# Gathering the tokens of eight experts at a time, with 512 moving columns, in a mixture-of-experts trunk

## The chip, the cores and the metric

The kernel runs on one core of one Trainium2 chip. The metric is the device time of one execution in microseconds (us); the times of several executions are given by their median.

## The reference

Two decoder layers over 256 tokens of width 1024. Layer 0 mixes tokens by causal pooling, layer 1 by dilated attention. Each layer ends in a mixture of 64 experts, of which every token uses 8, and one shared expert. Every half layer is modulated by a shift, a scale and a gate from a condition vector. Cut to the part around the change:

```python
hf = x * (1.0 + sc2) + sh2                       # 256 x 1024
scores = sigmoid(hf @ w_router)                  # 256 x 64, top 8 of 64 experts for each token
for each expert e, with the tokens that chose it:
    gu = hf[tokens] @ w_exp_gu[e]                # 1024 -> 512
    y  = (silu(gu[:, :256]) * gu[:, 256:]) @ w_exp_down[e]     # 256 -> 1024
    routed[tokens] += top_w[tokens, e] * y
y = routed + shared_expert(hf)
x = layer_norm(ALPHA * x + (1.0 + g2) * y)
```

All weights are f32: 2 MB + 1 MB for one expert, 192 MB for the experts of one layer, read from HBM once per layer.

## The kernel before

Each of the five engines has its own hand-ordered program; semaphores tie them. Nothing is scheduled by a planner: the order on an engine is the order of the lines. `moe(L)` exists once for PE (TensorE, L1223), DVE (VectorE, L997) and ACT (ScalarE, L691); SP issues the weight transfers (L455).

Each expert gets 64 slots for its tokens. DVE compares each token's slot number with 0..63 (L993) and so makes a 0/1 *slot matrix* `Pm`, tokens by slots, for four experts (a quad, 4 x 64 = 256 slots) at a time. PE *gathers* by multiplying: `gather(b, f)` (L1251) writes the tokens' values of two of the eight 128-wide slices of the width into PSUM bank 7, with the token values `hfs` as stationary operand (a high and a low part, in fp32r) and 256 columns of `Pm` as moving operand. That is 2 slices x 2 parts x 2 token tiles = 8 matmuls; four such gathers fill `XgT` for one quad. DVE copies the even ones out of PSUM (L1018), ACT the odd ones (L726). `Pm` and `XgT` have two buffers each, by quads.

The expert loop (PE: L1292) works on pairs of experts, four pairs in one pass of the loop's body, eight passes a layer. For a pair, PE does in this order: the up projection (L1307, 32 matmul instructions, two experts side by side in halves of the array), the scatter of the pair before (L1266, 8 fp32r matmuls of 512 columns), one gather for the next quad (L1256, 8 matmuls of 256), two transposes of the hidden values (L1319), two of the slot matrix (L1321), two small products for the slot weights (L1323), a second gather for the next quad, which waits until DVE has copied the first one out of the bank, and the down projection (L1335, 16 instructions). After every second pair DVE builds the slot matrix of the quad after the next.

SP waits for PE's up (L482) or down projection (L485) of a pair and then fills that pair's two weight slots with the experts four later (L484, L487).

Before the loop PE projects the shared expert (L1238), gathers the first quad into four banks (L1274), transposes the shared hidden values (L1280), waits for ACT to copy them (L713) and projects them down (L1286); then comes the first pair. The slot matrices of the first two quads are made by then (L1003).

## Time and profile before

| | us |
|---|---|
| median of 3 runs | 1605.59 |
| lowest and highest of them | 1604.74, 1610.23 |
| the profiled execution, as timed | 1609.87 |
| its span, first to last instruction | 1608.1 |

| engine | busy us | share of the span | instructions |
|---|---|---|---|
| PE, matmuls | 1493.8 | 93% | 8434 |
| PE, weight loads | 876.0 | 54% | 8434 |
| DVE | 495.8 | 31% | 991 |
| ACT | 397.1 | 25% | 629 |
| POOL | 98.0 | 6% | 77 |

Busy times are sums over instructions as the profile models them; matmuls are pipelined, so a busy PE need not be at its best. In the lines of the timeline, the first number is the start in us from the start of the span, the second the time from the first start to the last end of a merged run of instructions, and "xN" how many they are. Starts are recorded; ends of matmuls are modelled. In brackets stands how long the engine was idle before and what it waited for. The pace of a run of matmuls is therefore read from starts alone: the start of the next group less the start of this one, over the count. The two expert loops run from 187 to 684 us and from 1092 to 1589 us of the span.

### The profile page before, as it was taken

To read this page: it belongs to the slowest core of one execution; us is meant where nothing else is said; L and a number is where in the kernel's file an instruction comes from. 1 tells how busy PE (TensorE), PEld (TensorE's weight loads), DVE (VectorE), ACT (ScalarE), POOL (GpSimd) and SP (SyncE) were. 2 spreads that over 40 slices of the span, in tenths; PEclk is the share of its full clock that TensorE was granted. 3 is DMA by queue.
4 is the path that set the end of the run, shared out by engine and by line. 5 is a ranking of instruction groups with operands and counts; after the bars stand their busy time and mean duration, and the time that the engine had idled before them with its cause. 6 is when DMAs were issued, how large, how long until landed. Compare 5 with 4: busy or idle time off the path is not lost.

```text
span 1608.1 us, 21115 instructions
## 1 busy us (share of the span) xinstructions
PE 1493.8 (93%) x8434; PEld 876.0 (54%) x8434; DVE 495.8 (31%) x991; ACT 397.1 (25%) x629; POOL 98.0 (6%) x77
## 2 busy tenths in 40 slices
PE   4998999999999999959999997889999999999995
PEld 1454445445454454449899995754545445454452
DVE  2125122222222222254545545441222222222224
ACT  1023111111111111233555555231111111111112
POOL 0003031000000000051000000032000000000001
PEclk7998999999999999979999997879999999999997
DMA  9786799999999999555353543467999999999990
GB/s 379 316 364 263 288 409 424 409 404 417 401 408 401 417 405 404 222 235 204 133 205 118 200 185 127 150 260 284 422 424 398 408 408 406 413 401 410 408 380 26
DMA packets 50037, 520.14 MB, mean 323 GB/s; under 512 B 5753, under 2 KB 6009, under 8 KB 7881
## 3 DMA queue, kind: packets, MB, share of 16 engines
q1 hardware_dynamic: 48584, 514.73, 78.9%
q0 software_dynamic: 1408, 4.79, 0.9%
q8 instruction: 32, 0.52, 0.1%
q14 instruction: 13, 0.10, 0.0%
HBM read 518.44 MB, written 1.05 MB: 323 GB/s over the span
## 4 chain that ended last, share of the span: by engine, by line
PE 87%; DVE 7%; ACT 2%; DMA 2%; issue 1%; SPq 0%; DVEq 0%; ACTq 0%
PE psum L1307 27%; PE psum L1335 14%; PE psum L1256 9%; PE psum L1266 8%; PE psum L1354 5%; PE psum L1355 4%; PE psum L1356 4%; DVE slots_of_tokens L1018 3%; PE psum L1153 2%; DMA weights<-in_ada_w 2%; PE psum L1184 2%; PE psum L1238 2%; PE psum L1214 2%; PE psum L1417 1%; PE psum L1430 1%
## 5 line engine op out<-in xcount | busy, mean ns | idle before, releaser
L1307 PE MATMUL psum<-weights,slots_of_tokens 128*64 128x512 f32 x2048 | 450.4, 592 | 0.0
L1307 PEld LDWEIGHTS psum<-weights,slots_of_tokens 128*64 128x64 f32 x2048 | 146.7, 137 | 292.9 <-issue 292.9
L1335 PE MATMUL psum<-weights,hidden_T 128*64 128x512 f32 x1024 | 233.8, 598 | 0.0
L1029 DVE SCALAR_TENSOR_TENSOR slot_rows<-psum,slot_weight,slot_rows 128x512 fp32r<-128x512 f32 x128 | 96.1, 751 | 275.6 <-ACT slot_rows L730 275.6
L1256 PE MATMUL psum<-slot_matrix,h_parts 128*128 128x256 f32 x1088 | 157.4, 288 | 15.5 <-DVE slots_of_tokens L1018 14.6
L1256 PEld LDWEIGHTS psum<-slot_matrix,h_parts 128*128 128x128 f32 x1088 | 142.0, 189 | 27.3 <-DVE slots_of_tokens L1018 20.1
L1266 PE MATMUL psum<-slot_rows,slots_T 128*128 128x512 f32 x528 | 140.6, 408 | 3.7 <-DVE slot_rows L1029 3.7
L1015 DVE TENSOR_TENSOR hidden<-gate,psum 128x256 f32<-128x256 f32 x64 | 27.0, 422 | 371.0 <-ACT gate L721 371.0
L1266 PEld LDWEIGHTS psum<-slot_rows,slots_T 128*128 128x128 f32 x528 | 94.2, 188 | 75.1 <-issue 57.3
L1335 PEld LDWEIGHTS psum<-weights,hidden_T 128*64 128x64 f32 x1024 | 67.7, 136 | 118.4 <-issue 109.7
L721 ACT ACTIVATE gate<-psum 128x256 f32<-128x256 f32 x64 | 24.6, 385 | 411.6 <-PE psum L1307 411.6
L730 ACT ACTIVATE slot_rows<-psum,slot_weight 128x512 fp32r<-128x512 f32 x128 | 87.9, 687 | 148.6 <-PE psum L1335 148.6
L1354 PE MATMUL psum<-h_transposed_high,slice_parts 128*128 128x256 f32 x384 | 110.2, 287 | 5.2 <-DVE slice_parts L408 3.3
L408 DVE TENSOR_TENSOR slice_parts<-weights,slice_parts 128x2048 fp32r<-128x2048 f32 x38 | 88.9, 2345 | 69.2 <-ACT slice_parts L745 69.2
L1355 PE MATMUL psum<-h_transposed_low,slice_parts 128*128 128x256 f32 x384 | 108.6, 283 | 0.0
L1356 PE MATMUL psum<-h_transposed_high,slice_parts 128*128 128x256 f32 x384 | 108.6, 283 | 0.0
L1018 DVE COPY slots_of_tokens<-psum 128x512 f32<-128x512 f32 x64 | 44.3, 692 | 137.9 <-PE psum L1256 137.9
L745 ACT CAST slice_parts<-weights 128x2048 fp32r<-128x2048 f32 x40 | 75.8, 1894 | 12.3 <-PE psum L1356 12.2
L1354 PEld LDWEIGHTS psum<-h_transposed_high,slice_parts 128*128 128x128 f32 x384 | 73.6, 192 | 8.5 <-issue 7.6
L1354 PE MATMUL psum<-slice_parts,h_transposed_high 128*128 128x256 f32 x256 | 74.0, 289 | 2.0 <-ACT h_transposed_high L767 2.0
L723 ACT COPY hidden_T<-psum 128x256 f32<-128x256 f32 x64 | 23.8, 372 | 202.5 <-PE psum L1323 202.5
L1355 PEld LDWEIGHTS psum<-h_transposed_low,slice_parts 128*128 128x128 f32 x384 | 73.7, 192 | 0.0
(179 smaller groups left out, 1496.5 us busy)
## 6 DMA issues: line engine op xcount, KB each, us to landing
weights<-in_exp_w_gu SPq DMA_DIRECT2D x128, 2048.0 KB, 12.7
weights<-in_exp_w_down SPq DMA_DIRECT2D x128, 1024.0 KB, 9.7
weights<-in_ada_w SPq DMA_DIRECT2D x24, 2048.0 KB, 10.8
weights<-in_attn_w_in SPq DMA_DIRECT2D x36, 1024.0 KB, 4.8
weights<-in_pool_w_in SPq DMA_DIRECT2D x2, 2048.0 KB, 31.2
weights<-in_pool_w_out SPq DMA_DIRECT2D x1, 4096.0 KB, 13.6
weights<-in_sh_w_gu SPq DMA_DIRECT2D x2, 2048.0 KB, 11.1
weights<-in_attn_w_out SPq DMA_DIRECT2D x4, 1024.0 KB, 4.8
```

Of the source, the lines that this page charges most:

```text
L408: ops.tensor_tensor(wr[:, n % 2, 1], slice_w(n), wr[:, n % 2, 0].bitcast(F32), ALU.subtract).then_inc(w_lo, 1)
L730: nc.scalar.activation(yw[:, 0, half * HALF:(half + 1) * HALF], PS[:, BD + half, :], ACT.Copy, scale=wslot[:, 0:1]).then_inc(lo.yh, 1)
L745: copy(wr[:, n % 2, 0], slice_w(n)).then_inc(w_hi, 1)
L1018: copy(XgT[:, (i // 2 + 1) % 2, k:k + 2], gathered()).then_inc(lo.copy_dve, 1)
L1029: V.scalar_tensor_tensor(yw[:, 1, c], PS[:, BD + half, :], wslot[:, 0:1], yw[:, 0, c].bitcast(F32), ALU.mult, ALU.subtract).then_inc(lo.yl, 1)
L1256: last = mm(PS[:, bank, c * QUAD * SLOTS:(c + 1) * QUAD * SLOTS], hfs[:, s, t, 2 * f + c, :], Pm[:, b, t].rearrange("p e s -> p (e s)"), s ...
L1266: last = mm(PS[:, 2 * t + half, :], PT[:, t * P:(t + 1) * P], yw[:, s, half * HALF:(half + 1) * HALF], start=False, stop=True, skip_group_ ...
L1307: last = mm(PS[j * SLOTS:(j + 1) * SLOTS, BGU, :], XgT[:, qb, k, s0:s0 + SLOTS], gu_w(2 * pq + j)[:, k, :], start=k == 0, stop=k == KD - 1 ...
L1335: last = mm(PS[j * SLOTS:(j + 1) * SLOTS, BD + half, :], HT[:, k, j * SLOTS:(j + 1) * SLOTS], dn_w(2 * pq + j)[:, k, half * HALF:(half + 1 ...
L1354: mm(out, *parts(0, 0), start=first, stop=False)
L1355: mm(out, *parts(1, 0), start=False, stop=False)
L1356: return mm(out, *parts(0, 1), start=False, stop=last)
```

## The change

Slot matrix, gathered tokens and gathers go by octs, eight experts and 512 slots, in place of quads. A gather in the loop covers one slice of the width and 512 columns, 4 matmuls in place of 8, for the same values. The loop's body holds eight pairs and runs four times a layer. The weight slots stay four, and SP's program for the experts is unchanged. Before the loop a whole oct has to be gathered: `gather_first` does it in two halves of four experts each (256 columns still), the second half between the transposes of the shared hidden values and their down projection. The gathered tokens and slot matrices are twice as large; the new halves lie over three rows of the modulation (whose order is changed for it, `SOURCE`) and over `hT`, which is read by the shared expert's up projection, so that DVE now waits for that (`sh_gu`) before it makes the second slot matrix. `wrec` and the place of `w2q` are given up for room.

```diff
-SH1, SC1, G1, SH2, SC2, G2 = range(MODS)
+SH1, SC1, G2, G1, SH2, SC2 = range(MODS)
+SOURCE = {SH1: 0, SC1: 1, G1: 2, SH2: 3, SC2: 4, G2: 5}
...
 QUAD = 4
 NQ = E // QUAD
-EPAD = E + 2 * QUAD
+OCT = 2 * QUAD
+NO = E // OCT
+EPAD = E + 2 * OCT
...
-        XgT = phase("slots_of_tokens", 0, [P, 2, KD, QUAD * SLOTS])
+        at_mods = arena + 4 * (UNITS * UNIT + 12288 + TT * D + 3 * D)
+        XgT = [nc.alloc_sbuf_tensor_at("slots_of_tokens0", [P, KD, OCT * SLOTS], F32, offset=at_mods),
+               phase("slots_of_tokens1", 0, [P, KD, OCT * SLOTS])]
...
-        Pm = phase("slot_matrix", 45056, [P, 2, TT, QUAD, SLOTS], F32R)
+        Pm = [phase("slot_matrix0", 45056, [P, TT, OCT * SLOTS], F32R),
+              nc.alloc_sbuf_tensor_at("slot_matrix1", [P, TT, OCT * SLOTS], F32R, offset=at_mods + 4 * KD * OCT * SLOTS)]
...
                 for f in (1, 3):
                     act.wait_ge(lo.fill, f + 1)
-                    copy(XgT[:, 0, 2 * f:2 * f + 2], gathered(FIRST[f])).then_inc(lo.copy_act, 1)
+                    first_slots(copy, 0, f).then_inc(lo.copy_act, 1)
                 act.wait_ge(sh_T, L + 1)
                 copy(HTs[:, :, :], PS[:, 2, :].rearrange("p (k t) -> p k t", k=KH)).then_inc(sh_HT, 1)
+                for f in (1, 3):
+                    act.wait_ge(lo.fill, 4 + f + 1)
+                    first_slots(copy, 1, f).then_inc(lo.copy_act, 1)
...
-                for b in range(2):
-                    slot_matrix(lo, b, b * QUAD)
+                slot_matrix(lo, 0, 0)
+                dve.wait_ge(sh_gu, TT * (L + 1))
+                slot_matrix(lo, 1, OCT)
                 V.memset(negmax[:, :], 0.0).then_inc(lo.h, 1)
-                for f in (0, 2):
-                    dve.wait_ge(lo.fill, f + 1)
-                    copy(XgT[:, 0, 2 * f:2 * f + 2], gathered(FIRST[f])).then_inc(lo.copy_dve, 1)
+                for q in range(2):
+                    for f in (0, 2):
+                        dve.wait_ge(lo.fill, 4 * q + f + 1)
+                        first_slots(copy, q, f).then_inc(lo.copy_dve, 1)
...
-                            if i % 2:
-                                slot_matrix(lo, i // 2, dve.snap(g * (2 * QUAD) + (i // 2 + 2) * QUAD))
-
-                    dve.wait_ge(lo.P, w * NQ + NQ + 2)
+                            if i % 4 == 3:
+                                slot_matrix(lo, i // 4, dve.snap(g * (2 * OCT) + (i // 4 + 2) * OCT))
+
...
-                def gather(b, f, bank=BG):
+                def gather_first(q, f):
 
                     for c in range(2):
                         for s in range(2):
                             for t in range(TT):
-                                last = mm(PS[:, bank, c * QUAD * SLOTS:(c + 1) * QUAD * SLOTS], hfs[:, s, t, 2 * f + c, :],
-                                          Pm[:, b, t].rearrange("p e s -> p (e s)"),
+                                last = mm(PS[:, FIRST[f], c * QUAD * SLOTS:(c + 1) * QUAD * SLOTS], hfs[:, s, t, 2 * f + c, :],
+                                          Pm[0][:, t, q * QUAD * SLOTS:(q + 1) * QUAD * SLOTS],
                                           start=s == 0 and t == 0, stop=s == 1 and t == TT - 1)
+                    last.then_inc(lo.fill, 1)
+
+                def gather(b, k):
+
+                    for s in range(2):
+                        for t in range(TT):
+                            last = mm(PS[:, BG, :], hfs[:, s, t, k, :], Pm[b][:, t, :],
+                                      start=s == 0 and t == 0, stop=s == 1 and t == TT - 1)
                     last.then_inc(lo.fill, 1)
...
                 for f in range(4):
-                    gather(0, f, FIRST[f])
+                    gather_first(0, f)
 
                 pe.wait_ge(sh_h, TT * (L + 1))
                 for k in range(KH):
                     for t in range(TT):
                         last = nc.tensor.transpose(PS[:, 2, k * T + t * P:k * T + (t + 1) * P], hsh[:, t, k::KH], ident)
                 last.then_inc(sh_T, 1)
+                for f in range(4):
+                    pe.wait_ge((lo.copy_dve, lo.copy_act)[f % 2], f // 2 + 1)
+                    gather_first(1, f)
...
-                    with pe.Fori(0, NQ // 2) as g:
-                        it = w * (NQ // 2) + g
-                        for i in range(4):
-                            n = it * 4 + i
-                            qb, pq = i // 2, i % 2
-                            slots = slice(pq * 2 * SLOTS, (pq + 1) * 2 * SLOTS)
-                            if pq == 0:
-                                pe.wait_ge(lo.copy_dve, n + 2)
-                                pe.wait_ge(lo.copy_act, n + 2)
-                            pe.wait_ge(lo.gu_in[2 * pq], it * 32 + 16 * (qb + 1))
-                            pe.wait_ge(lo.gu_in[2 * pq + 1], it * 32 + 16 * (qb + 1))
+                    with pe.Fori(0, NO // 2) as g:
+                        it = w * (NO // 2) + g
+                        for i in range(8):
+                            n = it * 8 + i
+                            ob, pair, ws = i // 4, i % 4, 2 * (i % 2)
+                            slots = slice(pair * 2 * SLOTS, (pair + 1) * 2 * SLOTS)
+                            if pair == 0:
+                                pe.wait_ge(lo.copy_dve, n + 4)
+                                pe.wait_ge(lo.copy_act, n + 4)
+                            pe.wait_ge(lo.gu_in[ws], it * 64 + 16 * (i // 2 + 1))
+                            pe.wait_ge(lo.gu_in[ws + 1], it * 64 + 16 * (i // 2 + 1))
...
-                            if pq == 0:
-                                pe.wait_ge(lo.P, it * 2 + (qb + 2))
-                            pe.wait_ge(lo.copy_act, n + 2)
-                            gather(1 - qb, 2 * pq)
+                            if pair == 0:
+                                pe.wait_ge(lo.P, it * 2 + (ob + 2))
+                            pe.wait_ge(lo.copy_act, n + 4)
+                            gather(1 - ob, 2 * pair)
...
-                            pe.wait_ge(lo.copy_dve, n + 3)
-                            gather(1 - qb, 2 * pq + 1)
-                            pe.wait_ge(lo.dn_in[2 * pq], it * 32 + 16 * (qb + 1))
-                            pe.wait_ge(lo.dn_in[2 * pq + 1], it * 32 + 16 * (qb + 1))
+                            pe.wait_ge(lo.copy_dve, n + 5)
+                            gather(1 - ob, 2 * pair + 1)
```

## Rows read from the trace of the kernel before

**Rows 1.** The page's head: span, then PE's busy time, share and instructions
```profile
span 1608.1 us, 21115 instructions
PE 1493.8 (93%) x8434; PEld 876.0 (54%) x8434; DVE 495.8 (31%) x991; ACT 397.1 (25%) x629; POOL 98.0 (6%) x77
```

**Rows 2.** The page's chain that ended last: shares by engine, by line
```profile
PE 87%; DVE 7%; ACT 2%; DMA 2%; issue 1%; SPq 0%; DVEq 0%; ACTq 0%
PE psum L1307 27%; PE psum L1335 14%; PE psum L1256 9%; PE psum L1266 8%; PE psum L1354 5%; PE psum L1355 4%; PE psum L1356 4%; DVE slots_of_tokens L1018 3%; PE psum L1153 2%; DMA weights<-in_ada_w 2%; PE psum L1184 2%; PE psum L1238 2%; PE psum L1214 2%; PE psum L1417 1%; PE psum L1430 1%
```

**Rows 3.** Windows view, one pass of the loop: busy us (count), clock, DMA, GB/s
```profile
348.46:410.30 61.84, 60.95 (x314) 30.22 (x312) 14.04 (x32) 10.87 (x20) 0.00 (x0) 1.00 1.00 415
```

**Rows 4.** Timeline, part of one pair in the first loop (start, us, what)
```profile
410.36 2.14 PE L1266 MATMUL psum<-slot_rows,slots_T 128*128 128x512 f32 x8
...
410.70 1.80 PE L1266 MATMUL psum<-slot_rows,slots_T 128*128 128x512 f32 x7
...
412.33 1.10 PE L1256 MATMUL psum<-slot_matrix,h_parts 128*128 128x256 f32 x8
413.27 0.41 PE L1319 MATMUL psum<-constants,hidden 128*128 128x128 f32 x2
...
413.47 0.69 DVE L1018 COPY slots_of_tokens<-psum 128x512 f32<-128x512 f32 x1 [2.16 <-PE psum L1256]
...
414.22 1.22 PE L1256 MATMUL psum<-slot_matrix,h_parts 128*128 128x256 f32 x8 [0.22 <-DVE slots_of_tokens L1018]
...
415.37 3.65 PE L1335 MATMUL psum<-weights,hidden_T 128*64 128x512 f32 x16
```

**Rows 5.** The page's costliest groups: the gather's weight loads
```profile
L1256 PEld LDWEIGHTS psum<-slot_matrix,h_parts 128*128 128x128 f32 x1088 | 142.0, 189 | 27.3 <-DVE slots_of_tokens L1018 20.1
```

**Rows 6.** The chain in order of time: an up projection; the first quad's gathers
```profile
372.64 6.87 PE psum L1307 x32
...
1080.21 3.84 PE psum L1256 x32
```

**Rows 7.** Timeline before the second loop: from the first gathers to the shared down projection
```profile
1081.20 0.69 DVE L1008 COPY slots_of_tokens<-psum 128x512 f32<-128x512 f32 x1 [4.67 <-PE psum L1256]
...
1083.88 0.65 PE L1280 MATMUL psum<-constants,shared_hidden 128*128 128x128 f32 x4
...
1084.56 0.59 ACT L713 COPY shared_hidden_T<-psum 128x512 f32<-128x512 f32 x1
1085.21 7.13 PE L1286 MATMUL psum<-weights,shared_hidden_T 128*128 128x512 f32 x16 [0.68 <-ACT shared_hidden_T L713]
```

**Rows 8.** Timeline of DVE: slot matrices before, in and behind a loop
```profile
1074.55 0.69 DVE L993 TENSOR_TENSOR slot_matrix<-slot_of_token,constants 128x512 fp32r<-128x512 f32 x1
...
410.89 0.42 DVE L1015 TENSOR_TENSOR hidden<-gate,psum 128x256 f32<-128x256 f32 x1 [5.13 <-ACT gate L721]
...
683.23 0.68 DVE L993 TENSOR_TENSOR slot_matrix<-slot_of_token,constants 128x512 fp32r<-128x512 f32 x1
...
684.03 0.23 DVE L1035 TENSOR_SCALAR slot_of_token<-slot_of_token 128x144 f32<-128x144 f32 x1
...
684.94 1.23 DVE L870 TENSOR_TENSOR psum<-psum,modulation 128x1024 f32<-128x1024 f32 x1 [0.68 <-PE psum L1266]
```

**Rows 9.** Issue of two up projections' weights; landing times of L484, 287 to 643 us
```profile
410.62 0.86 SPq L484 DMA_DIRECT2D weights<-in_exp_w_gu  x2
...
DMA to landing us min/median/max: 8.6/11.6/14.6
```

**Rows 10.** Line L1292, PE's branch; PE around it; instruction queue, 170 to 260 us
```profile
L1292 PEldq COMPARE_BRANCH  x1: 237/237/237, 245.5 to 245.5; - x1
...
245.36 3.65 PE L1335 MATMUL psum<-weights,hidden_T 128*64 128x512 f32 x16
...
q8 instruction: 3, 0.05, 0.2%
```

**Rows 11.** DMA view from 260 to 650 us: the only queue with packets
```profile
q1 hardware_dynamic: 14524, 159.02, 99.4%
```

## The prediction: what does the wider gather do to the time?

> **What bounds the kernel now.** I read the page's head first: PE is busy 93% of the span, DVE 31% [rows 1]. Busy is not yet bound, so the chain of work that ended last comes next: 87% of it is PE, and its largest lines belong to the expert loop: up projection 27%, down projection 14%, gather 9%, scatter 8% [rows 2]. The windows view shows one pass of the loop's body: 61.84 us for four pairs, 15.46 a pair, with PE busy 60.95 of it at the full granted clock (1.00, 2.4 GHz). The DMA share is 1.00 there too, at 415 GB/s [rows 3], so the transfers must be looked at before PE may be called the bound. The landing times settle it: weights for the next use of two slots are issued at 410.62 and land after 14.6 us at the latest [rows 9]. They are used two pairs later, when the up projection starts; that one starts some 8.4 us after the issue in its own pair (issue 410.62, down projection 415.37 plus its 3.65, [rows 4, 9]), so 8.4 + 15.46 = 23.8 us after the issue. Nine us are spare. PE sets the pace; SP follows it.
>
> Inside a pair PE has one gap, 0.22 us ahead of the second gather, where it waits for DVE's copy of the first out of the same bank [rows 4].
>
> **What a gather costs, and what 512 columns make of it.** The page's row of the gather's weight loads, 1088 of 189 ns [rows 5], invites the thought that half as many instructions cost half as much. The starts say otherwise. The first gather of the pair takes 413.27 - 412.33 = 0.94 us for 8 matmuls of 256 columns, 0.1175 each [rows 4]; a run of 32 of them before the loop takes 3.84, 0.120 each [rows 6]. The scatter beside it is the same kind of matmul (fp32r, 128 x 128 stationary, own weight load each) with 512 columns: seven starts from 410.70 to 412.33 are 1.63 us, 0.233 each [rows 4]. Twice the columns cost 1.96 times as much. A gather of 4 x 0.233 = 0.932 replaces one of 8 x 0.119 = 0.952 (the middle of the two readings): 0.02 us. The extra time of the first matmul after an idle engine, 410.70 - 410.36 = 0.34 for 512 columns, is 0.11 over the pace and stays as it is. There are two gathers a pair and 32 pairs in each of 2 loops: 128 x 0.02 = 2.6 us saved.
>
> The bounds: the fastest pace of 512 columns in the trace is that of the up projection, 6.87 us for 32 [rows 6], 0.215 each; then 4 x 0.215 = 0.859, 0.093 less, 11.9 us in all. The slowest is the scatter with its first matmul, 1.97 us for 8, 0.246 each, which would make a gather 0.985, 0.033 more, 4.2 us in all. I take 0.233 because that row has type, array use and width of the new gather.
>
> The Trainium skill ("TensorE: Matmul & The Clock Gate", section "Back-to-back issue gap") puts the gap of isolated warm matmuls at N/2.4 + 2.5 ns: 109 ns for 256 columns and 216 for 512. By it a gather falls from 873 to 864 ns and the loop saves 1.2 us. The rows are slower at both widths (117 to 120, and 233), but agree that hardly anything is left per instruction.
>
> **The wait in the pair.** The bank is still filled by two gathers in turn, the copy is still 128 x 512, 0.69 us, and between the two gathers lie the same transposes, so the 0.22 us stay [rows 4]. The copy starts when the first gather ends, which comes with it.
>
> **Gathers before the loop.** This is new work: 4 more gathers of 8 matmuls of 256 columns per layer, 32 x 0.120 = 3.84 us [rows 6]. They stand after the four transposes of L1280. Now the down projection L1286 starts 1085.21 - 1083.88 = 1.33 us after these transposes start, of which 0.68 is idle, waiting for ACT [rows 7]. Afterwards: four transposes at about 0.12 (the pace of a 256-column gather matmul, taken as bound) 0.48, then 3.84, so 4.32 us. ACT's copy (1084.56 + 0.59) is done long before, so that wait vanishes; the net is 4.32 - 1.33 = 3.0 us per layer, 6.0 in two. The four new bank waits of PE should not show: the copies of the first half end 0.9 us or more before the bank is needed again. If each cost as much as the wait inside the pair, 0.22 us, it would be 1.8 more in all; below 3.0 it cannot go by more than the reading of the transposes, 0.3 in all. The 3 us are paid: L1286 is on the chain, and what follows it on PE is the first pair, whose weights were issued ahead of the loop. Both layers run this same order.
>
> **DVE's part.** A slot matrix of 128 x 1024 should take twice 0.68, some 1.3 us [rows 8]; two per oct-pair of the loop instead of four, so the sum is the same. In the loop DVE is idle 5.1 us before the next hidden product [rows 8], which covers 0.65 more; if that cover were gone, it would cost 0.65 x 8 = 5 us. Before the loop the first matrix ends near 1076.1 and PE's gathers follow near 1080 (32 x 0.120 ahead of the transposes at 1083.88, [rows 6, 7]). The second matrix is now queued behind `sh_gu`, which comes when the shared up projection ends, at 1080.21 in the chain [rows 6]; with 1.5 us it ends near 1081.8. Behind it on DVE stands the first copy, which started at 1081.20 [rows 7]: 0.6 us late, but its bank is wanted only at 1084.4. The memset that lets the first pair go comes near 1081.9 as well, and is wanted when L1286 ends, after 1092. Behind each loop a last, unused matrix runs, at 683.23; DVE was free at 684.26 and took up the next work, released by PE, at 684.94 [rows 8]. With 0.65 more it is free at 684.9: 0 to 0.1 us each, 0.1 in all.
>
> **Transfers and order.** SP's program, the four weight slots and the waits on them are as before; the pair gets 0.04 us shorter, against nine us spare [rows 9]. The other edits (modulation rows renamed, `wrec` dropped, buffers moved) move no instruction between engines; the two extra copies of ACT and of DVE per layer lie beside PE's 7.13 us of L1286 [rows 7].
>
> **The sum.** -2.6 in the loops, +6.0 before them, +0.1 behind: +3.5 us. The profiled execution was timed 1609.87, so it would be 1613.4; it lies 4.3 above the median of the runs, and I put the same difference on the median: 1605.59 + 3.5 = 1609.1 us, 0.2% slower. A measurement of this kernel tells about 0.5%, 8 us, from no change; this is less.
>
> **Rivals.** First, *weight loads set the gather's pace*: half the instructions, half the time. Then 0.476 us are saved in each of 128 gathers, 60.9 us, and the time is 1605.6 - 60.9 + 6.1 = 1550.8. For it speaks only that loads and matmuls come one to one [rows 1, 5]; against it that the scatter, with a load for every 512 columns, has 0.233 and not 0.12. A milder form is the bound of 0.215: 1605.6 - 11.9 + 6.1 = 1599.8, still within 0.5%. The skill's page named above also gives a sustained 131 ns per matmul of 512 columns in streams with weight loads; a loop at that pace would be the first rival over again, and the trace shows 233 at the full clock.
>
> Second, *the loop's code no longer stays with PE*, the case on the slow side. One pass has 312 matmuls and as many weight loads now [rows 3]; with eight pairs of 70 and 70 it has 1120. The instruction queue moved 3 packets between 170 and 260 us [rows 10] and none from 260 to 650 [rows 11], over six jumps back: today's body is kept. If the longer one is not, each of 3 jumps a layer waits for a fetch. PE's branch runs at 245.5, when the down projection has just begun (245.36, 3.65 us) [rows 10], so about 3.3 us are covered; it costs from there on. The trace has no such fetch; below stands 0, above the landing of weights under full load, 11.6 us [rows 9], 8.3 exposed, 50 us for six. It would pass 8 us in all when a fetch takes over 4.1 us. I price it at the fastest landing under load, 8.6: 5.3 x 6 = 32 us, 1641.
>
> The skill ("Runtime: NRT & Kernel Launch", section "Instruction fetch mechanics") gives PE room for 2048 instructions, refilled by 256, by which 1120 and some waits fit and nothing is lost. It also says that a taken branch out of a window of two pages forces a fetch; today's 624 and more instructions are over two pages of 256, and rows 11 show no fetch, so that sentence does not hold for PE here.
>
> Third, *the gather is not what it says*, say the wide matmul runs as two halves or at the pace with the first one in: no gain or 4.2 lost, and the gathers before the loop stay: 1611.7 to 1615.9.
>
> **Chances.** The forecast, 1606 to 1612: 0.72. Full pace in the gather, 1599.8: 0.08. Half the time, 1550.8: 0.03. Code fetched anew, 1612 to 1655: 0.09. No gain or a small loss, with waits at the new gathers, 1611.7 to 1616: 0.08. The range 1599.5 to 1614 leaves out the half-time case, most of the fetch case and the end of the last: about 0.14. Faster by over 0.5% (below 1597.6): 0.04. Slower by over 0.5% (above 1613.6): 0.13, the fetch case and part of the last. The rest, 0.83, is no change that can be told.
>
> **What would show each step.** In the changed kernel: 4 matmuls of 128x512 per gather, starts 0.23 us apart (0.215 or 0.12 speak for the rivals); about 0.2 us of wait before the second gather; 15.4 us a pair; 32 more gather matmuls per layer between the transposes and the shared down projection, which starts 3.0 us later against the first gather; no idle PE between passes of the body, and no packets of the instruction queue in the middle of a loop; SP waiting for PE, not PE for weights. The prediction is wrong if starts are closer than 0.22, if PE is idle at passes, or if a wait shows up in the new gathers.

## The result: 0.35% slower, and where the time went

| | before | after |
|---|---|---|
| median of 20 runs each, same chip (us) | 1607.30 | 1612.55 |
| lowest to highest | 1603.82 to 1610.63 | 1605.87 to 1616.74 |
| profiled execution, timed (us) | 1609.87 | 1612.53 |
| its span | 1608.1 | 1610.8 |

The ratio after/before is 1.0035, with a 95% interval of 1.0024 to 1.0047: a small loss, clear of its interval, and under the 0.5% that was set as the bound of "no change". By the ratio that is 5.6 us (3.9 to 7.6); the two medians differ by 5.25.

The head of the page after and the shares of its chain (span, then busy time, share and instructions of each engine; then the share of the chain by engine) stand beside [rows 1, 2]:

```profile
span 1610.8 us, 20051 instructions
PE 1494.2 (93%) x7986; PEld 845.9 (53%) x7986; DVE 499.6 (31%) x963; ACT 399.2 (25%) x633; POOL 98.6 (6%) x77
...
PE 87%; DVE 7%; ACT 2%; DMA 2%; issue 1%; SPq 0%; DVEq 0%; ACTq 0%
```

448 matmuls are gone and PE's busy time has not moved: 1493.8 before, 1494.2 after. What bounds the kernel is the same as before, to the percent.

The costliest groups put the two gathers side by side. First the row of before, then that of after with its weight loads (count | busy us, mean ns of one | idle time before them, and what ended it):

```profile
L1256 PE MATMUL psum<-slot_matrix,h_parts 128*128 128x256 f32 x1088 | 157.4, 288 | 15.5 <-DVE slots_of_tokens L1018 14.6
```

```profile
L1276 PE MATMUL psum<-slot_matrix,h_parts 128*128 128x512 f32 x512 | 146.5, 408 | 15.8 <-DVE slots_of_tokens L1029 15.8
...
L1276 PEld LDWEIGHTS psum<-slot_matrix,h_parts 128*128 128x128 f32 x512 | 91.1, 188 | 38.1 <-DVE slots_of_tokens L1029 21.3
```

Of after the group holds the loops alone (the 128 gather matmuls before the loops have a line of their own, L1267). Two things can be read here: a weight load takes what it took, 188 ns against 189 [rows 5]; and the wait for DVE's copy has grown from 14.6 to 15.8 us in all (whether that cost anything is read below). The mean of one matmul (288, 408) is the time inside the pipeline and not the pace; for that one needs the starts. This is one pair of the first loop after, PE alone (start us, us, what, idle before):

```profile
415.19 1.08 PE L1276 MATMUL psum<-slot_matrix,h_parts 128*128 128x512 f32 x4
416.11 0.39 PE L1341 MATMUL psum<-constants,hidden 128*128 128x128 f32 x2
...
417.05 1.20 PE L1276 MATMUL psum<-slot_matrix,h_parts 128*128 128x512 f32 x4 [0.24 <-DVE slots_of_tokens L1029]
418.18 3.65 PE L1357 MATMUL psum<-weights,hidden_T 128*64 128x512 f32 x16
```

From start to start the first gather takes 416.11 - 415.19 = 0.92 us (0.94 before, [rows 4]) and the second 418.18 - 417.05 = 1.13 (415.37 - 414.22 = 1.15 before). So each gather gains its 0.02 us; half as many instructions bring no more. Over all 64 pairs the means say the same: 0.944 to 0.928 us for the first gather, 1.146 to 1.126 for the second. The wait grew by 0.02 and lost nothing: from the first transposes to the second gather it is 417.05 - 416.11 = 0.94 us, 0.95 before (414.22 - 413.27, [rows 4]), so the copy is done as soon as it was, and only the transposes ahead of the wait end sooner.

One pass of before was four pairs in 61.84 us [rows 3]. A window of after that holds a little more than four pairs (busy us and count of each engine, granted clock, DMA share, GB/s):

```profile
345.00:406.70 61.70, 60.71 (x282) 28.02 (x280) 13.89 (x30) 10.95 (x21) 0.00 (x0) 1.00 0.99 408
```

The granted clock is 1.00 here too (the full level, 2.4 GHz). The pair is not read from this window but from the starts of the up projections: a mean of 15.42 us over the first loop, in place of 15.46. Measured from the start of the first up projection to the start of the last matmul of the last down projection, the loops took 494.22 and 494.02 us before and 492.97 and 493.14 after: -1.25 and -0.88, 2.1 us in all.

Ahead of the second loop, PE after, against [rows 7]:

```profile
1083.93 0.64 PE L1299 MATMUL psum<-constants,shared_hidden 128*128 128x128 f32 x4
1084.33 4.08 PE L1267 MATMUL psum<-slot_matrix,h_parts 128*128 128x256 f32 x32
1088.24 1.02 PE L1308 MATMUL psum<-weights,shared_hidden_T 128*128 128x512 f32 x2
```

From the transposes to the shared down projection it is 1088.24 - 1083.93 = 4.31 us, where it was 1.33: +2.98. In the first layer it is 183.40 - 179.09 = 4.31 as well, against 1.32. None of the new waits of these gathers shows: no idle time stands in brackets. Together +5.96 us.

Two things happened behind the loops that no step had. The first is behind the first loop. DVE and POOL in the trace after:

```profile
685.37 1.22 DVE L1003 TENSOR_TENSOR slot_matrix<-slot_of_token,constants 128x1024 fp32r<-128x1024 f32 x1
...
686.55 8.99 POOL L416 TENSOR_TENSOR slice_parts<-weights,slice_parts 128x2048 fp32r<-128x2048 f32 x2 [434.83 <-ACT slice_parts L755]
686.71 4.46 DVE L1046 TENSOR_SCALAR slot_of_token<-slot_of_token 128x160 f32<-128x160 f32 x1
691.54 1.23 DVE L880 TENSOR_TENSOR psum<-psum,modulation 128x1024 f32<-128x1024 f32 x1 [0.37 <-DVE slot_of_token L1046]
...
696.33 1.23 DVE L880 TENSOR_TENSOR psum<-psum,modulation 128x1024 f32<-128x1024 f32 x1
```

And the same place before, behind the shift of 0.23 us and the first product at 684.94 [rows 8]:

```profile
684.40 8.99 POOL L408 TENSOR_TENSOR slice_parts<-weights,slice_parts 128x2048 fp32r<-128x2048 f32 x2 [435.55 <-ACT slice_parts L745]
...
689.65 3.76 DVE L887 SCALAR_TENSOR_TENSOR norm_shift<-mean_variance,inverse_deviation 128x1 f32<-128x1 f32 x1
693.33 1.22 DVE L870 TENSOR_TENSOR psum<-psum,modulation 128x1024 f32<-128x1024 f32 x1
```

The shift of the slot numbers takes 4.46 us in place of 0.23, because it starts 0.16 us after POOL's first slice (686.55, two slices of 4.5 us) and ends about when that slice does (686.55 + 4.5 = 691.05; 686.71 + 4.46 = 691.17). Before, it started at 684.03 and was over 0.14 us before POOL began (684.40); there a later and smaller operation, the norm's shift of 128x1, was caught by the second slice and took 3.76 us in place of 0.16. The doubled last slot matrix, 1.22 us for 0.68, is what moved the slot shift behind POOL's start. From the start of the loop's last down matmul (681.20, 683.34) to the second norm product it is 12.13 us before and 12.99 after: +0.86. In the second layer the two don't meet (the shift takes 0.24), but there the first norm product comes later. DVE after, then before:

```profile
1591.71 0.24 DVE L1046 TENSOR_SCALAR slot_of_token<-slot_of_token 128x160 f32<-128x160 f32 x1
1592.72 1.23 DVE L880 TENSOR_TENSOR psum<-psum,modulation 128x1024 f32<-128x1024 f32 x1 [0.76 <-PE psum L1285]
```

```profile
1589.12 0.23 DVE L1035 TENSOR_SCALAR slot_of_token<-slot_of_token 128x144 f32<-128x144 f32 x1
1590.05 1.23 DVE L870 TENSOR_TENSOR psum<-psum,modulation 128x1024 f32<-128x1024 f32 x1 [0.69 <-PE psum L1266]
```

The last down matmul of the loop starts at 1588.35 and 1586.29, so the product comes 4.37 us behind it after and 3.76 before, +0.62 with unrounded starts; the span ends 22.41 and 21.79 us behind it, +0.62 again. The shift itself starts 0.54 us later, by the larger slot matrix; the rest, an idle DVE of 0.76 us for 0.69, is attributed to PE's scatter, but the scatter's first matmuls start at the same distance in both (2.45 to 3.22 us behind the down matmul), so what holds the product there is not shown.

**The sum of the stages** is 5.96 - 2.13 + 0.86 + 0.62 = +5.3 us, 1.0033, inside the interval of the ratio. The two profiled spans differ by 2.7 only, since single executions also differ in stretches in which both kernels do the same. Behind the first loop the modulation matmuls met a granted clock of 0.60 before and 0.99 after (windows of 706.90 to 709.90 and 709.90 to 711.80 us), and the router's scores of the second layer took longer before as well. First before, then after:

```profile
706.92 3.09 PE L1153 MATMUL psum<-weights,condition_repeated 128*32 128x512 f32 x16
...
1057.50 7.06 PE L1230 MATMUL psum<-router_weights,h_transposed 128*128 128x64 f32 x32 [0.83 <-ACT h_transposed L360]
```

```profile
709.92 1.92 PE L1164 MATMUL psum<-weights,condition_repeated 128*32 128x512 f32 x16
...
1059.15 4.91 PE L1241 MATMUL psum<-router_weights,h_transposed 128*128 128x64 f32 x32 [0.83 <-ACT h_transposed L368]
```

That is 1.17 us and another 2.15. Such differences come and go between executions (see the last section), and they are why the change is read stage by stage.

### The profile page after: what moved, and what is told of

The parts are those of the page before. It is cut to its first block, busy times and chain, and to the rows that moved or that the text cites. A ratio compares the mean times of both kernels' runs of the same rounds, so it can differ in the third digit from the quotient of the medians.

```text
span 1610.8 us, 20051 instructions
## 1 busy us (share of the span) xinstructions
PE 1494.2 (93%) x7986; PEld 845.9 (53%) x7986; DVE 499.6 (31%) x963; ACT 399.2 (25%) x633; POOL 98.6 (6%) x77
## 4 chain that ended last, share of the span: by engine, by line
PE 87%; DVE 7%; ACT 2%; DMA 2%; issue 1%; SPq 0%; DVEq 0%; ACTq 0%
PE psum L1329 27%; PE psum L1357 14%; PE psum L1276 9%; PE psum L1285 8%; PE psum L1376 5%; PE psum L1377 4%; PE psum L1378 4%; DVE slots_of_tokens L1029 3%; PE psum L1164 2%; DMA weights<-in_ada_w 2%; PE psum L1195 2%; PE psum L1249 2%; PE psum L1225 2%; PE psum L1439 1%; PE psum L1452 1%
## 5 line engine op out<-in xcount | busy, mean ns | idle before, releaser
L1276 PE MATMUL psum<-slot_matrix,h_parts 128*128 128x512 f32 x512 | 146.5, 408 | 15.8 <-DVE slots_of_tokens L1029 15.8
L1276 PEld LDWEIGHTS psum<-slot_matrix,h_parts 128*128 128x128 f32 x512 | 91.1, 188 | 38.1 <-DVE slots_of_tokens L1029 21.3
L1376 PEld LDWEIGHTS psum<-h_transposed_high,slice_parts 128*128 128x128 f32 x384 | 73.6, 192 | 8.3 <-issue 7.3
L1378 PEld LDWEIGHTS psum<-h_transposed_high,slice_parts 128*128 128x128 f32 x384 | 73.6, 192 | 0.0
```

Source lines behind the costliest of these rows:

```text
L1276: last = mm(PS[:, BG, :], hfs[:, s, t, k, :], Pm[b][:, t, :], start=s == 0 and t == 0, stop=s == 1 and t == TT - 1)
L1376: mm(out, *parts(0, 0), start=first, stop=False)
L1378: return mm(out, *parts(0, 1), start=False, stop=last)
```

## Experiments

The theory: PE's pace is set by columns at these widths, so 512 columns give 0.02 us a gather, and the loss is new work at the ends of the loops: the four gathers before each, and a later DVE behind them, which in the first layer collides with POOL. The rivals: the longer body costs something in the loops that hides a larger gain of the width, the new waits cost what the gathers seem to, the pace of 0.23 is a matter of transfers beside it, or the collision is chance.

### Before, with the four extra gathers only

```diff
                 last.then_inc(sh_T, 1)
+                for f in range(4):
+                    pe.wait_ge((lo.copy_dve, lo.copy_act)[f % 2], f // 2 + 1)
+                    gather(1, f, FIRST[f], count=False)
                 pe.wait_ge(sh_HT, L + 1)
```

> The kernel before with only the work ahead of the loop added: four more gathers of 8 matmuls of 256 columns between the transposes of the shared hidden values and their down projection (they write the same banks again and nobody reads them; PE also waits for the second slot matrix at the start, which is long there). Theory A (these gathers are paid, less the 0.68 us in which PE waited for ACT): shared down projection 3.0 us later against the transposes in each layer, loops unchanged at 15.46 us a pair, total +6.0 us, ratio 1.0037. Rival (they lie in time that something else sets anyway, a transfer or ACT, and the loss of the changed kernel comes from the loop or its end): less than 1 us a layer, total under +2, ratio below 1.0012.

Measured: 1612.62 us (1609.81 to 1614.39) beside 1604.68 of the kernel before, ratio 1.0041 (1.0026 to 1.0057). The loops are untouched (494.27 and 494.29 us). The chain in order of time ahead of the second loop (start us, us, what):

```profile
1081.73 0.48 PE psum L1281 x4
1082.21 3.83 PE psum L1256 x32
```

0.48 + 3.83 = 4.31 us from the transposes to the shared down projection, the value of after. The part done alone gives, by the stages, 5.96 us where the whole change has 5.3: what the loops give back (2.1) is a little more than what is lost behind them (1.5). The two ratios cannot be told apart.

### After, with the loop's gathers in two halves of 256 columns

```diff
-                    for s in range(2):
-                        for t in range(TT):
-                            last = mm(PS[:, BG, :], hfs[:, s, t, k, :], Pm[b][:, t, :],
+                    for c in range(2):
+                        for s in range(2):
+                            for t in range(TT):
+                                last = mm(PS[:, BG, c * 256:(c + 1) * 256], hfs[:, s, t, k, :], Pm[b][:, t, c * 256:(c + 1) * 256],
```

> The changed kernel with each gather of the loop issued as 8 matmuls of 256 columns again, all else of the octs kept. Theory A (columns set the pace, an instruction costs next to nothing): starts 0.12 us apart, 0.95 us a gather in place of 0.93, pairs back at 15.46 us, loop 1.1 us longer each, total +2 us on the changed kernel (ratio to the kernel before 1.0045 to 1.005). Rival (weight loads set the pace of a gather): the gather would be near twice as long as with 512 columns, 60 us in all; and if octs themselves cost something in the loop, the pairs would not come back to 15.46 but lie above it.

```profile
416.46 1.10 PE L1277 MATMUL psum<-slot_matrix,h_parts 128*128 128x256 f32 x8
417.40 0.41 PE L1342 MATMUL psum<-constants,hidden 128*128 128x128 f32 x2
...
418.35 1.22 PE L1277 MATMUL psum<-slot_matrix,h_parts 128*128 128x256 f32 x8 [0.22 <-DVE slots_of_tokens L1029]
419.50 3.65 PE L1358 MATMUL psum<-weights,hidden_T 128*64 128x512 f32 x16
```

These are the rows of a pair (PE, start to start): the gathers are back at 0.94 and 1.15 us, the wait at 0.22, the loops at 494.25 and 494.21 us, +1.28 and +1.07 on after. That undoes the gain of the 512 columns and nothing else, so the loops' 2.1 us is the width; the kernel without the shift below runs the same loops as after in 493.46 and 493.42 us, so a loop's length is sure to some 0.5 us only, and the width is worth 1.6 to 2.4 us in all. The ratio, 1.0072 (1.0055 to 1.0089, median 1617.16), is larger than was expected. By the stages it should be 5.96 + 0.86 + 0.62 + 0.2 = 7.7 us, 1.0048. The two profiled spans differ by just that (1615.7 and 1608.1), but the execution of before that was profiled was timed 1609.87 us, where the median beside this run is 1604.68. So the other 3.9 us of the ratio may lie in which executions the medians fall on (see the last section); why all six times of this kernel are long (1615.24 to 1621.52) was not seen, and this stays open.

### After, with the loop's gathers in four quarters of 128 columns

The same edit with four quarters.

> The changed kernel with each gather of the loop issued as 16 matmuls of 128 columns, four times the weight loads for the same columns. It looks for the width at which loads do set the pace. A load of 128 columns cannot start more often than about every 0.10 to 0.12 us (the small products of 4 columns start 0.098 apart in the trace before), while 128 columns stream in about 0.06. Theory A: loads bind here: 16 x 0.11 = 1.8 us a gather in place of 0.93, pairs near 17.2 us, loops 56 us longer each. If columns alone set the pace at every width: 16 x 0.06, no change.

```profile
421.05 1.90 PE L1277 MATMUL psum<-slot_matrix,h_parts 128*128 128x128 f32 x16
422.78 0.47 PE L1342 MATMUL psum<-constants,hidden 128*128 128x128 f32 x2
```

1.73 us for 16, 0.108 each; the loops take 544.50 and 544.46 us, a pair 17.03, the kernel 1711.56 (one execution). Here the count of instructions does set the pace: 0.108 us for 128 columns, against 0.118 for 256 and 0.23 for 512. The change from 256 to 512 lies on the part of the curve where columns are paid for; from 128 to 256 it would have nearly halved the gather (1.73 to 0.94). This is the regime of the first rival, and the kernel before was just past it.

### After, with a loop body of 16 pairs

```diff
-                    with pe.Fori(0, NO // 2) as g:
-                        it = w * (NO // 2) + g
-                        for i in range(8):
-                            n = it * 8 + i
+                    with pe.Fori(0, NO // 4) as g:
+                        it = w * (NO // 4) + g
+                        for i in range(16):
+                            n = it * 16 + i
```

(PE alone, with the semaphore counts that follow from it.)

> The changed kernel with PE's loop body unrolled to 16 pairs (two passes a layer, 2240 matmuls and loads a pass), same order of work. If PE's code memory holds the body of 8 pairs but not this one, instruction packets appear in the middle of the loops and the one jump back per layer finds its target gone: a fetch. Theory A: the jump runs at the start of a down projection of 3.65 us, so a fetch of up to about 3.3 us is covered and the pairs around the jump stay at 15.4 us; total within 2 us of the changed kernel. Rival (a fetch costs more than its cover): one pair per layer is longer by the rest, 5 us or more; with no packets in the loops the body of 16 still stays and nothing can be said on the price.

Measured: 1620.48 us (one execution), loops of 498.55 and 496.43: +5.6 and +3.3 on after. The DMA view from 310 to 650 us (packets, MB, share), first of after, then of this kernel:

```profile
q1 hardware_dynamic: 12673, 138.43, 99.1%
```

```profile
q1 hardware_dynamic: 12519, 136.20, 98.3%
q8 instruction: 14, 0.23, 0.3%
```

The jump itself (PE's queue) and PE around it, with two windows behind:

```profile
L1314 PEldq COMPARE_BRANCH  x1: 6077/6077/6077, 430.7 to 430.7; - x1
...
430.53 3.65 PE L1357 MATMUL psum<-weights,hidden_T 128*64 128x512 f32 x16
437.40 8.78 PE L1329 MATMUL psum<-weights,slots_of_tokens 128*64 128x512 f32 x32 [3.22 <-issue]
...
430.00:440.00 10.00, 6.78 (x27) 2.10 (x27) 2.72 (x4) 1.96 (x3) 0.00 (x0) 0.88 1.00 423
440.00:450.00 10.00, 9.76 (x47) 4.88 (x43) 1.24 (x3) 0.67 (x2) 0.00 (x0) 0.95 0.63 231
```

The body now has 2240 matmuls and weight loads, and one jump a layer costs: the branch takes 6.08 us (0.24 in before, [rows 10]), the down projection covers part of it, and PE stands 3.22 us with "issue" as the reason. Then the clock falls below its full level (0.88 in the window of the jump, 0.95 in the next) and the up projection takes 8.78 us; the next one, at 454.54 us, takes 7.04 again. The pair across the jump lasts 18.82 us for 15.43, and the next one 17.14. In the second layer the branch takes 5.76 us and PE stands 2.87; there the granted clock stays at 1.00, the up projection takes 7.09, the pair 18.48 and the next one 15.45. So the fall of the clock belongs to one of the two jumps only. The second rival's mechanism exists, and sits between 1120 and 2240 such instructions; its price is a branch of 5.8 to 6.1 us, of which 3.1 to 3.4 show in the pair. Neither theory had the size: A had put nothing on it, B at least 5. At 8 pairs nothing of it is there: queue q8, the one with 14 packets above, has none in after between those at 304.8 and 719.3 us.

The Trainium skill ("Runtime: NRT & Kernel Launch", "Instruction fetch mechanics") gives PE room for 2048 instructions. 1120 matmuls and loads kept and 2240 fetched lie on its two sides; that a jump out of a window of two pages of 256 forces a fetch is contradicted again by the 1120.

### After, with gathers in bf16

```diff
-                            last = mm(PS[:, BG, :], hfs[:, s, t, k, :], Pm[b][:, t, :],
+                            last = mm(PS[:, BG, :], hfs[:, s, t, k, :].bitcast(BF16)[:, 1::2], Pm[b][:, t, :].bitcast(BF16)[:, 0:HALF],
```

The gathered values are not those of the tokens here; count, width and order of the instructions are kept.

> The changed kernel with the gathers of the loop in bf16: the upper halves of the same token values as stationary operand and 512 halves of the slot matrix as moving operand (the gathered values are then not those of the tokens; only the time is meant). It asks why 512 columns take 0.233 us in fp32r and 0.215 a pass in the f32 up projection. If the type sets it: starts 0.215 apart, a gather 0.86, the loops 4.6 us shorter each. If the full-width weight load ahead of each matmul sets it, whatever the type: 0.233 as before.

```profile
424.02 0.81 PE L1276 MATMUL psum<-slot_matrix,h_parts 128*128 128x512 bf16 x3
424.66 0.39 PE L1341 MATMUL psum<-constants,hidden 128*128 128x128 f32 x2
...
L1276 PEld LDWEIGHTS psum<-slot_matrix,h_parts 128*128 128x128 bf16 x512 | 39.9, 99 | 68.4 <-DVE slots_of_tokens L1029 21.4
```

The last row is the page's group of weight loads. Of each first gather the trace has only three of the four matmuls (448 records for 512 loads), so the pace is read over three: 0.64 us, 0.213 each, where fp32r has 0.23; weight loads of 99 ns for 188. The loops take 486.10 and 485.99, -6.9 and -7.15 on after (-4.6 was expected), a pair 15.2; the kernel 1595.84 (one execution). What was not expected is in the second gather, the one behind the wait: it falls from 1.12 to 0.97 us (medians of 64), 0.16 where the pace gives 0.07. The rest is as long as the weight load is shorter (188 - 99 = 89 ns), as it would be if the load of the first matmul behind a wait stands in the open; that reading was not tested. So the 0.015 us by which the gather's 0.230 lies over the up projection's pace of 0.215 [rows 6] goes with its type, and not with something that the loop's transfers do. Whether it is the load or the matmul of fp32r that costs it, this run does not separate, since both change.

### After, without the shift of the slot numbers

```diff
                     dve.wait_ge(lo.P, w * NO + NO + 2)
-                    V.tensor_scalar(rank[:, :, :], rank[:, :, :], -float(SLOTS), None, ALU.add).then_inc(lo.rank, 1)
-                    dve.wait_ge(lo.rank, w + 1)
```

The shift serves a second wave of slots, which these inputs don't have.

> The changed kernel without the shift of the slot numbers at the end of a wave (left out; it matters only where an expert has more than 64 tokens, which these inputs don't have). In the changed kernel this DVE instruction took 4.46 us behind the first loop, beside two POOL instructions of 4.5 us, and 0.23 in the kernel before, where POOL started just after it; before, another DVE instruction was hit by POOL instead, for 3.76 us. Theory A: without the shift the collision moves back to the later instruction (about 3.7 us there), DVE's second product of the norm comes 12.1 us after the last down projection in place of 13.0: 0.9 us gained, ratio to the kernel before 0.0005 lower than that of the changed kernel. Rival (the collision is paid once more in the changed kernel): 4 us gained.

```profile
682.02 8.99 POOL L416 TENSOR_TENSOR slice_parts<-weights,slice_parts 128x2048 fp32r<-128x2048 f32 x2 [434.85 <-ACT slice_parts L755]
...
687.26 3.77 DVE L897 SCALAR_TENSOR_TENSOR norm_shift<-mean_variance,inverse_deviation 128x1 f32<-128x1 f32 x1
690.96 1.22 DVE L880 TENSOR_TENSOR psum<-psum,modulation 128x1024 f32<-128x1024 f32 x1
```

With the slot shift gone, the norm's shift is caught again, as in before, and the second norm product comes 690.96 - 678.81 = 12.15 us after the start of the last down matmul: before has 12.13, after 12.99. The +0.86 is this collision. In the second layer the first norm product is back at 3.74 us (1590.02 - 1586.28) for 4.37, so the +0.62 hangs on the shift being there, too. Together that is 1.5 us. The medians agree: 1610.41 (1609.44 to 1614.52) beside 1608.71, ratio 1.0024 (1.0010 to 1.0038), 0.0011 or 1.8 us under that of after; the intervals overlap, so it is the trace that shows it.

### After, with the unused gathers cut short; and the same for before

The last pass gathers an oct (a quad in before) that no expert reads. Both kernels have their last pass written out here, with a number of passes lower by one (DVE writes that number), and each gather of that unused set is one matmul of 4 columns.

```diff
+                def one_pass(it, final=False):
...
-                            gather(1 - ob, 2 * pair)
+                        gather(1 - ob, 2 * pair, final and ob)
...
+                with pe.Fori(0, passes) as g:
+                    one_pass(g)
+                one_pass(passes, True)
```

> The changed kernel with PE's last pass written out, and in its second half the gathers for the oct that doesn't exist cut to one matmul of 4 columns each (the values are never used). DVE writes the number of passes for it. Theory A (a gather costs its 0.93 us on the path, unused or not): 8 gathers a layer, each 0.93 less about 0.1 to 0.2 for the small one, so 6.0 to 6.6 us a layer, 12 to 13 in all; 1607.3 + 4 to 5.3 - 12.5, about 1599.5, ratio to the kernel before 0.995. Rival (with shorter pairs at the end something else ends last, DVE's copies or ACT's, or the weights): less than 5 us in all.

```profile
1562.04 0.27 PE L1280 MATMUL psum<-slot_matrix,h_parts 128*128 128x4 f32 x1
1562.75 3.65 PE L1359 MATMUL psum<-weights,hidden_T 128*64 128x512 f32 x16 [0.44 <-DVE slot_weight L1037]
```

Measured: 1598.03 us (1597.74 to 1603.86), ratio to before 0.9956 (0.9940 to 0.9972), faster than both kernels, and the best of the versions that gather every token. The loops take 488.01 and 487.98 us, 5.0 and 5.2 less than after (6.0 to 6.6 was expected). A pair without its gathers is 14.07 us and not 15.43 - 1.84: PE now stands 0.44 us for DVE's slot weight, which the second gather had covered. So a gather taken away gives 0.68 us of its 0.92. In this trace the slot shift started 0.06 us before POOL's first slice (681.31, 681.37) and took its 0.24 us, so whether the two collide hangs on a few tenths of a microsecond.

> The same cut made in the kernel before: its last pass written out, the four gathers for the quad that doesn't exist cut to one matmul of 4 columns each. Theory A: 4 gathers a layer at 0.95 less 0.1 to 0.2, 3.0 to 3.4 us a layer, 6 to 7 in all, ratio 0.996. With it the two kernels do the same number of useful gathers, and octs should then be ahead by the loop's 2 us or level, not behind by 5. Rival (octs are slower for a reason other than the gathers ahead of the loop and the unused ones): the oct kernel with the same cut stays behind this one.

1602.97 us (1597.93 to 1607.63) beside 1608.71, ratio 0.9977 (0.9957 to 0.9996); loops of 491.28 and 491.57, 2.9 and 2.45 less than before. Four gathers a layer go here, eight there. With this work gone from both, the octs stand at 0.9956 and the quads at 0.9977, with overlapping intervals: the times cannot order them. The two traces put them level: the loops of the octs are 6.9 us shorter, they pay 5.96 before the loops and some 0.5 behind. So what octs lose against quads in the change is no property of the 512 columns, it is that a set of eight is twice as large at both ends of the loop: four more gathers stand before it, in the open, and for that four more of the 64 inside it are unused. The forecast did not have to count the unused ones apart, since the number of gathers within the loops is the same, 64 a layer.

## Why the prediction was right, and where it was short

Predicted were 1609.1 us and +3.5; measured 1612.55 and, by the ratio, +5.6 (3.9 to 7.6), by the stages of the two traces +5.3. It is slower, by less than 0.5%, and the median lies in the range of 1599.5 to 1614.0. It lies 0.55 us outside the narrower 1606 to 1612 that was given 0.72, and the loss was put too low: 3.5 us is 1.0022, just outside the interval of the ratio. The mechanism is the one forecast, with one term mis-sized.

- **PE bounds, transfers follow.** Right. PE's busy time and the chain's shares are unchanged, and the waits of the loop are for DVE's copy alone.
- **The gather's pace, 0.233 us for 512 columns.** Right: (416.11 - 415.19)/4 = 0.230, near the scatter's 0.233 [rows 4], not the 0.215 of the up projection and not 0.12. The bf16 run shows that choosing the row with the same type was the right choice between the bounds, and the 128-column run shows when the rival's view would have been right.
- **-2.6 us in the loops.** -2.1. The gathers read 0.94 to 0.92 and 1.15 to 1.13, as reckoned; against the split kernel, which differs in nothing else, the width is worth 2.35. What is missing, 0.5 us, is of the size by which equal loops differ among the traces (494.02 to 494.29 with 256 columns, 492.97 to 493.46 with 512). "The 0.22 us stay" became 0.24, with the second gather no later for it.
- **+6.0 before the loops.** +5.96, and +2.98 a layer again when done alone. The idle time that was there (0.68 us) is used up, and the four new waits cost nothing, as argued.
- **+0.1 behind the loops.** +1.48, the term that was mis-sized: +0.86 behind the first loop and +0.62 behind the second. The 0.65 us of the larger slot matrix (0.54 measured) were weighed against PE's next release only, with DVE free at 684.9 and wanted at 684.94. Behind the second loop the product came 0.62 later all the same, which leaves no such slack; why is open. Behind the first, the step did not ask what the next instruction on DVE would meet. POOL's slices began 0.14 us after that instruction's end before, and moving it past them made it 4.46 us. That no row of POOL was looked at there is the fault of the argument. The path lost only 0.86 of the 4.2 us, because the same block of POOL's had already been costing 3.6 us at the norm's shift.
- **Base.** 1.7 of the 3.4 us between 1609.1 and 1612.55 is that the median of before was 1607.30 over 20 runs and 1605.59 over the three that the forecast had.
- **Rivals.** The milder form of the first (0.215) would need the gather's matmuls to be no fp32r. The second, code no longer kept, is real at twice the body and absent at this one; its price was put at 5.3 us a jump, and at twice the body 3.1 to 3.4 us show, plus 1.7 where the clock fell. The upper end of that case, 1655 us, is 4 us short of its own terms (1609.1 + 50). The third did not occur.
- **Luck.** The loss of 5.3 by the stages against 3.5 is 1.8 us of error, and the base another 1.7 in the same direction; the range was wide enough for both, since it had been drawn for the fast pace of 0.215 and for small losses, not for a DVE that comes late.

The Trainium skill ("SBUF — State Buffer", section "Who interferes with whom") has the rule that the forecast missed. The rows show it first: beside POOL's slices the tensor_scalar of 128x160 took 4.46 us and the norm's shift, which reads two SBUF tensors, 3.76, while the product on PSUM (L870, L880) kept to 1.23. The page says that VectorE and GpSimd share one pair of SBUF ports, held for a whole instruction by whoever issues first, and that a VectorE operation needs it in its two-port modes or with two SBUF inputs. All four rows agree; in which mode the tensor_scalar ran they do not show.

## What to carry to other kernels

When a wider operation replaces two narrower ones, take its cost from the starts of a neighbour with the same width and type, and ask whether columns or weight loads set the pace at the present width; past that point wider buys almost nothing, while everything staged in units of the wider set, what must be there before a loop and what is made in vain at its end, doubles and stands in the open. When an operation grows beside another engine's, follow not only who waits for it but also what its successors on that engine now run against; starting 0.54 us later turned 0.23 us into 4.46 here. And gathers made for nobody in a last pass were worth more here (10 us) than the change.

## What was not expected of the hardware

**A gather matmul by width and type, at the full clock** (start to start, own weight load each): fp32r 0.230 us at 512 columns, 0.118 at 256, 0.108 at 128; bf16 0.213 at 512. The weight load's own duration is 188 ns in fp32r and 99 in bf16; at 256 columns of fp32r it hardly shows any more, since two such matmuls take 0.235 us for the 0.230 of one of 512.

**A jump whose target is not kept** took PE's queue 6.08 us in the first loop and 5.76 in the second, with 2240 matmuls and loads in the body. PE stood 3.22 and 2.87 us. Behind the first the granted clock was 0.88 and 0.95 in two windows of 10 us, so part of each ran at 1.2 GHz; behind the second it stayed at 1.00.

**The run times of one kernel lie on levels, and ahead of the loops alone equal kernels differ by 5 us.** Before was timed near 1604.6 and near 1609.3 in the same series, and in a later one three times of 23 near 1599.3. In the traces of after and of the kernel without the shift, with the same instructions up to there, the first projection reads so (PE and the window of 19 us, clock third from the end):

```profile
43.16 16.25 PE L1195 MATMUL psum<-weights,h_transposed 128*128 128x512 f32 x32 [0.83 <-issue]
...
41.00:60.00 19.00, 18.17 (x47) 8.11 (x49) 1.04 (x2) 1.72 (x3) 0.00 (x0) 0.82 1.01 418
```

```profile
42.08 13.97 PE L1193 MATMUL psum<-weights,h_transposed 128*128 128x512 f32 x32 [0.83 <-issue]
...
41.00:60.00 19.00, 18.17 (x55) 7.47 (x54) 1.44 (x2) 1.78 (x4) 0.00 (x0) 0.98 1.01 413
```

The granted clock is 0.82 in one and 0.98 in the other, 2.3 us in this one projection, and the first loops start at 190.37 and 185.35 us. Less the 2.98 us of the extra gathers where they are made, four of the ten traces start their first loop at 182.4 to 184.1 us and six at 186.9 to 188.1, kernels of both kinds among each. The levels of the whole time are not made there alone: the two spans above, 5.0 us apart at the first loop, end 2.7 apart (1610.8 and 1608.1), though the shift is worth another 1.5 in the same direction. What decides which level an execution gets was not tried. It is as large as the whole effect of the change, so a single time could not have told its sign.
